# Hybrid decoder step: a bf16 scratch copy of the weights in device memory, and moved steps in the FFN interleave

## The diff under test

A scratch `wb` in device memory holds a bf16 copy of each unit of both layers. GpSimd issues, between the loads into the ring, transfers from device memory to device memory that convert a unit (192 in all, one for each unit of each layer, at most 16 outstanding): two after each of the loads 6 to 27, then one after every third load. A load whose unit was converted at least 12 loads earlier waits for the conversion and reads the bf16 copy; others read the float32 weight as before. The tables `PLACES` of TensorE, ScalarE and VectorE are changed in some places; the rows of stages 2, 3, 5, 6 and 7 are alike, and stages 1 and 4 differ from them.

```diff
@@ -41,6 +41,8 @@
 
 NSLOT = 9
 KORDER = (0, 1, 2, 3, 6, 7, 4, 5)
+NCONV = 16
+CONV_AHEAD = 12
 PIECES = ((0, 8), (8, 8), (16, 6))
 CONV_PARTS = ((0, 10), (10, 20), (20, 31))
 
@@ -187,37 +189,37 @@
 PLACES = {
     "PE": (
@@ -187,37 +189,37 @@
 PLACES = {
     "PE": (
-        "9000230231221401104230c000000203113130220062a000000500000000",
-        "0d000000000000000005000055b100090c2000000c02208a000000500000",
...
+        "9000230231221401104230c000000203113121220062a000000500000000",
+        "0d0000000000000005000055b100090c200000092122008a000000500000",
...
     "ACT": (
-        "900030403030700020404030201030505040402020600503030600000000",
-        "00900000000010101010500070e010009050303030c0040a030302050000",
...
+        "900030403030700020404030201030505040303020600503030600000000",
+        "009000000010101010500070e010009050303030b030020a030302050000",
...
     "DVE": (
-        "0102020207000000000002030a080a020103030a08030000000000000000",
...
+        "01020202070000000002030a080a020103030a0603020000000000000000",
...
@@ -340,6 +342,7 @@
     conf_sT = dout("conf_sT", [128, 2, 2, 16, 30])
     hgrn_sT = dout("hgrn_sT", [128, 2, 16, 2, 64])
     x1_d = nc.dram_tensor("x1", [128, NTILE, 8, W], F32).ap()
+    wb_d = nc.dram_tensor("wb", [2, 96, 128, 1024], BF16).ap()
 
     with ExitStack() as es:
         def sb(name, shape, dt):
@@ -465,10 +468,11 @@
         cpa_out, cpb_out, cpd_out = Tally("cpa_out", 16), Tally("cpb_out", 16), Tally("cpd_out", 16)
         csa_out, csb_out, csd_out = Tally("csa_out", 16), Tally("csb_out", 16), Tally("csd_out", 16)
         hp_out = Tally("hp_out", 16)
+        wb_out = [Tally("wb_out%d" % i, 16) for i in range(NCONV)]
         udx_in = [Tally("udx_in%d" % c, 16) for c in range(2)]
         outs = x_out + hs_out + [cpa_out, cpb_out, cpd_out, csa_out, csb_out, csd_out, hp_out]
         tallies = [pe_done, act_done, dve_done] + w_in_slot + [cst_in, par_in, pw_in, id_in, sa_in, sb_in, sd_in]
-        tallies += [t for b_ in x_in for t in b_] + sh_in + udx_in + outs
+        tallies += [t for b_ in x_in for t in b_] + sh_in + udx_in + wb_out + outs
         mbank, fbank = Banks(PM), Banks(PF)
 
         def unit(*name):
@@ -476,26 +480,47 @@
 
         def wait_unit(pe, *name):
             pe.wait_ge(w_in_slot[slot_of[name]], name)
+
 
 
         def gpsimd(pool):
             pool.dma(PWB[:], pwbd_d).then_inc(pw_in, "pw")
             pool.dma(IDOB[:], ident_d).then_inc(id_in, "id")
             src_of = {"in": w_in_u, "out": w_out_u, "gate": w_gate_u, "up": w_up_u}
-            last = {}
+            row_of = {"in": 0, "out": 20, "gate": 28, "up": 50}
+            todo = [name for l in range(2) for name, slot in units if name[0] == l * NTILE]
+            made, last = {}, {}
+
+            def source(name):
+                l, kind, i = name[0] // NTILE, name[1], name[2]
+                if kind == "down":
+                    k0, nk = PIECES[name[3]]
+                    return w_down_u[l, i, :, k0 * 128:(k0 + nk) * 128], wb_d[l, 72 + 3 * i + name[3], :, 0:nk * 128], nk * 128
+                return src_of[kind][l, i], wb_d[l, row_of[kind] + i], 1024
+
+            def convert(i):
+                n = len(made)
+                src, copy, w = source(todo[n])
+                if n >= NCONV:
+                    pool.wait_ge(wb_out[n % NCONV], ("wb", n - NCONV))
+                pool.dma(copy, src).then_inc(wb_out[n % NCONV], ("wb", n))
+                made[(todo[n][0] // NTILE,) + todo[n][1:]] = (n, i)
+
             for k in range(8):
                 pool.wait_ge(x_in[0][k], ("x", 0))
-            for name, slot in units:
-                l, kind, i = name[0] // NTILE, name[1], name[2]
+            for i, (name, slot) in enumerate(units):
+                src, copy, w = source(name)
+                n, at = made.get((name[0] // NTILE,) + name[1:], (None, 0))
+                if n is not None and i - at >= CONV_AHEAD:
+                    pool.wait_ge(wb_out[n % NCONV], ("wb", n))
+                    src = copy
                 if slot in last:
                     pool.wait_ge(pe_done, ("used", last[slot]))
                 last[slot] = name
-                if kind == "down":
-                    k0, nk = PIECES[name[3]]
-                    src, w = w_down_u[l, i, :, k0 * 128:(k0 + nk) * 128], nk * 128
-                else:
-                    src, w = src_of[kind][l, i], 1024
                 pool.dma(WR[:, slot, 0:w], src).then_inc(w_in_slot[slot], name)
+                for _ in range(2 if 6 <= i < 28 else int(i >= 28 and i % 3 == 0)):
+                    if len(made) < len(todo):
+                        convert(i)
 
 
         def tensor(pe):
```

More of the change, by code:

```diff
@@ L189 @@
         "",
-        "9000230231221401104230c000000203113130220062a000000500000000",
-        "0d000000000000000005000055b100090c2000000c02208a000000500000",
[L192 to L196, removed]
+        "9000230231221401104230c000000203113121220062a000000500000000",
+        "0d0000000000000005000055b100090c200000092122008a000000500000",
+        "0d0000000000000005000055b100090c200000092122008a000000500000",
+        "0d00000000000000050000605b10090c200000092122008a000000500000",
+        "0d0000000000000005000055b100090c200000092122008a000000500000",
+        "0d0000000000000005000055b100090c200000092122008a000000500000",
+        "0d0000000000000005000055b100090c200000092122008a000000500000",
         "090000000000000000000000000000000000000000000000000000000000",
@@ L201 @@
         "",
-        "900030403030700020404030201030505040402020600503030600000000",
-        "00900000000010101010500070e010009050303030c0040a030302050000",
[L204 to L208, removed]
+        "900030403030700020404030201030505040303020600503030600000000",
+        "009000000010101010500070e010009050303030b030020a030302050000",
+        "009000000010101010500070e010009050303030b030020a030302050000",
+        "00900000001010101050008030c0009050303030b030020a030302050000",
+        "009000000010101010500070e010009050303030b030020a030302050000",
+        "009000000010101010500070e010009050303030b030020a030302050000",
+        "009000000010101010500070e010009050303030b030020a030302050000",
         "009000000000000000000000000000000000000000000000000000000000",
@@ L214 @@
         "07030404030402010a00020202010c00020403020b000000000000000000",
-        "0102020207000000000002030a080a020103030a08030000000000000000",
[L216 to L220, removed]
+        "01020202070000000002030a080a020103030a0603020000000000000000",
+        "01020202070000000002030a080a020103030a0603020000000000000000",
+        "0102020207000000000203060b0c020103030a0603020000000000000000",
+        "01020202070000000002030a080a020103030a0603020000000000000000",
+        "01020202070000000002030a080a020103030a0603020000000000000000",
+        "01020202070000000002030a080a020103030a0603020000000000000000",
         "010202020200000000000000000000000000000000000000000000000000",
```

## The program it belongs to

```python
for l in range(DEPTH):                       # DEPTH = 2
    h = rmsnorm(x, norm_mix_pre[l])
    (a_b, a_c, a_u, b_p, c_q, c_f, c_i, c_g, d_a, d_g) = jnp.split(h @ w_in[l], N_BLOCKS, axis=-1)
    ...
    mix = jnp.concatenate([ya, yb, yc, yd], axis=-1) @ w_out[l]
    x = x + rmsnorm(mix, norm_mix_post[l])
    h = rmsnorm(x, norm_ffn_pre[l])
    ff = (jax.nn.silu(h @ w_gate[l]) * (h @ w_up[l])) @ w_down[l]
    x = x + rmsnorm(ff, norm_ffn_post[l])
```

## The kernel as it stood

| | before |
|---|---|
| median of 3 runs | 1888.63 us (1878.65 to 1912.78) |
| the profiled execution's own time | 1889.06 us |
| its span (slowest core) | 1887.5 us |
| spans of the 8 cores | 1861.1 to 1887.5 us |
| granted TensorE clock of the cores | 0.936 to 0.942 |
| TensorE busy | 1679.8 us (89%) |
| VectorE, ScalarE busy | 45%, 42% |
| software DMA queue (weights) | 197.38 MB, 70.6% of 16 engines' span |
| hardware DMA queue (x, states) | 52.60 MB, 9.8% |
| HBM read, written | 416.70 MB, 21.69 MB |

### Its profile

The page is one execution under the profiler, slowest core; times in us unless marked ns, Lnnn a source line. Parts: engine busy times, 40 slices in busy tenths (PEclk is TensorE's granted clock), DMA queues, the critical chain, the costliest instruction groups (busy, mean ns, idle before and its releaser), DMA issues.

```text
span 1887.5 us, 37460 instructions; the slowest of 8 cores (1861.1 to 1887.5 us)
## 1 busy us (share of the span) xinstructions
PE 1679.8 (89%) x14064; PEld 1329.3 (70%) x14064; DVE 841.7 (45%) x1790; ACT 783.8 (42%) x1200; POOL 409.3 (22%) x774
## 2 busy tenths in 40 slices
PE   5587999979899799997999979999899989899996
PEld 3355777857678576885768757687677867678885
DVE  5536453336435255343563435533454335543412
ACT  2543465423643236532355324543255432544212
POOL 2111222212112121221212212122221222212221
PEclk9877999999999898998989989899898999989998
DMA  9644977999669996799858988589885898857994
GB/s 196 112 66 66 153 110 103 135 202 153 103 90 153 176 162 110 114 158 168 141 88 123 174 146 139 87 120 186 145 141 78 129 199 134 144 86 125 184 141 107
DMA packets 147247, 252.37 MB, mean 134 GB/s; under 512 B 20352, under 2 KB 37888, under 8 KB 147072
## 3 DMA queue, kind: packets, MB, share of 16 engines
q0 software_dynamic: 110880, 197.38, 70.6%
q1 hardware_dynamic: 36192, 52.60, 9.8%
HBM read 416.70 MB, written 21.69 MB: 232 GB/s over the span
## 4 chain that ended last, share of the span: by engine, by line
PE 62%; DMA 12%; SPq 8%; ACT 7%; DVE 6%; issue 4%; DVEq 0%; ACTq 0%; POOLq 0%
PE pf L92 36%; PE pm L92 25%; SPq L128 8%; DMA XB<-x 6%; DMA XB<-xT 4%; ACT L98 3%; DVE FFR L101 2%; DMA UDX<-FFR 2%; DVE NTMP L109 2%; ACT TMPF L98 1%; ACT SQM L98 1%; ACT MR L98 1%; DVE ACTB L101 1%; PE pm L95 1%; DMA WR<-w_in_u 0%
## 5 line engine op out<-in xcount | busy, mean ns | idle before, releaser
L92 PE MATMUL pf<-HF,WR 128*128 128x272 bf16 x5632 | 711.4, 287 | 65.5 <-ACT TMPF L98 65.5
L92 PEld LDWEIGHTS pf<-HF,WR 128*128 128x128 bf16 x5632 | 562.2, 101 | 198.5 <-issue 80.3
L92 PE MATMUL pf<-ACTB,WR 128*128 128x272 bf16 x2816 | 330.6, 279 | 0.0
L101 DVE TENSOR_TENSOR ACTB<-pf,TMPF 128x544 bf16<-128x544 f32 x176 | 127.1, 722 | 435.6 <-PE pf L92 312.1
L92 PEld LDWEIGHTS pf<-ACTB,WR 128*128 128x128 bf16 x2816 | 275.5, 98 | 50.6
L92 PE MATMUL pm<-H,WR 128*128 128x272 bf16 x2304 | 285.2, 282 | 17.5 <-DMA WR<-w_in_u 5.7
L92 PEld LDWEIGHTS pm<-H,WR 128*128 128x128 bf16 x2304 | 225.5, 99 | 73.8 <-issue 30.2
L98 ACT ACT_TABLE_LOAD x143 | 183.5, 1283 | 120.1 <-PE pm L92 65.9
L98 ACT ACTIVATE TMPF<-pf 128x544 f32<-128x544 f32 x176 | 109.5, 622 | 257.6 <-PE pf L92 249.3
L128 POOL DMA_DIRECT2D WR<-w_gate_u x176 | 94.8, 539 | 328.7 <-PE pf L92 254.0
L98 ACT ACTIVATE MR<-pm 128x544 f32<-128x544 f32 (+4 forms) x184 | 94.0, 524 | 173.1 <-PE pm L92 172.8
(11 more groups left out here) (116 smaller groups left out, 1358.1 us busy)
## 6 DMA issues: line engine op xcount, KB each, us to landing
WR<-w_gate_u POOLq DMA_DIRECT2D x176, 256.0 KB, 6.8
WR<-w_up_u POOLq DMA_DIRECT2D x176, 256.0 KB, 6.9
WR<-w_in_u POOLq DMA_DIRECT2D x160, 256.0 KB, 5.8
WR<-w_down_u POOLq DMA_DIRECT2D x128, 256.0 KB, 6.1
WR<-w_out_u POOLq DMA_DIRECT2D x64, 256.0 KB, 4.7
WR<-w_down_u POOLq DMA_DIRECT2D x64, 192.0 KB, 6.5
XB<-xT SPq DMA_DIRECT2D x32, 272.0 KB, 14.5
x<-FFR SPq DMA_DIRECT2D x32, 272.0 KB, 22.1
```

The source lines that it names most:

```text
L92: return Ins(self.h and self.h.matmul(out, lhsT=lhsT, rhs=rhs, start=start, stop=stop))
L101: return Ins(self.h and self.h.tensor_tensor(out=out, in0=in0, in1=in1, op=op))
```

## Forecast, written ahead of the run

The matmuls were taken to bound the kernel, TensorE busy 89% of the span. Gains of 24 us, 18 us and about 6 us, less 4 us lost, made net 44 us, so 1845 us, range 1800 to 1890.

## Timing with the edit

Run time went up by 1.1%.

The changed kernel is slower: 1901.72 us median of 6 runs (1896.29 to 1905.28) against 1882.65 us median of 6 runs of the kernel before on the same chip, ratio 1.0107 with a 95% interval of 1.0073 to 1.0142. The profiled execution of the changed kernel took 1905.28 us, span 1903.7 us.

A forecast was written before the change was run, and what follows sets the result against it.

The forecast's parts named there:

- the 44 conversions packed into tile 0 need 77 us of transfer time, where the stretch 47:188 has about 70 us free: 4 us lost: Tile 0's mixer: 77 us of conversions against some 70 us free, if the next two slices leave a half; 4 us lost.
- Faster weight transfers alone are worth nothing; what they crowd out is worth something.: TensorE waited for a weight unit once, 5.7 us; at saturated tile boundaries the next x load delays ScalarE's squares and evacuations.
- The last two boundaries give back about 12 us each: At the last two tile boundaries, idle time and clock together give back about 12 us each, 24 us.
- Four or five earlier ones about 4 us each, 18 us: Four or five earlier tile boundaries gain about 4 us each, 18 us, with three loads and one conversion costing 4.4 against 5.2 us.
- The steps moved within the FFN about 6 us: Within the FFN, the moved steps save about 6 us of the waits for TMPF.
- The transfer time of the weight queue: Software queue: 96 direct loads and 192 conversions at 1.74 us, 672 copies at 0.9 us, make 1105 us, 230 us less.
- The strongest way to the other side: Device-memory copies cost twice a load, tile 0 starves, boundaries up to two thirds of the span slow by 8 us each: 1905 us.

## Review

### Why the prediction was wrong

The forecast was 1845 us, faster; the kernel got slower by 1.1%, 1901.72 us at the median.

**The main cause of the measured outcome.** The change puts 44 conversions behind the loads of the first tile's mixer, in the same queue, where the transfer engines have no time to spare. With the change the first mixer ends (its first HF, the input of the FFN, starts) at 217.6 us instead of 157.0 us, and that loss of 60.6 us is larger than all that the copies give back later, 44.4 us. Three runs show that it is these conversions and their place. With no conversion in the first mixer it ended at 158.2 us (that kernel took 1.0181 of the time before all the same, as copies then came too late: three of its later passes, which read float32 and made copies side by side, took 198.1, 263.7 and 244.9 us instead of 186.3, 238.0 and 225.7 us). With 22 at this place it ended at 193.0 us. With 24 of them some 18 loads later it ended at 156.6 us, and that kernel took 0.9889 (0.9808 to 0.9969) of the time before. There the conversions stand behind the stretch with full transfer engines and also behind the transfers that this mixer waits for; no run parts these two.

**The step that failed: "the 44 conversions packed into tile 0 need 77 us of transfer time, where the stretch 47:188 has about 70 us free: 4 us lost".** The term measured 60.6 us instead of 4 us, and this alone turned the sign. Its arithmetic was off, but little: 77 less 70 is 7, and by its own half for the two later slices (they had 0.59 and 0.53 free) 47:188 has 64 us and the term is 13 us. The price of a conversion was right: I took 1.74 us of all 16 engines, and the packets of a conversion took 1.7 us over the whole kernel, 2.0 us in the first mixer. What failed was to set free time of a stretch against transfers that stand ahead of others in a queue. They are issued from 19.6 us on, while the transfer engines of the kernel before were full until about 62 us; the free time lay behind that. Each load waited for what stood ahead of it: the last of the 28 w_in and w_out units landed at 176.7 us instead of 105.2 us, behind 42 conversions, 1.7 us later for each. The prediction also had no term for the other queue, and this was the larger share: TensorE waited 33.8 us for UDX, the small transfers that spread the input of the wide convolution (1.1 us before), and 24.2 us for weights of w_in (5.7 us before). UDX landed after 29.7 us at the median instead of 5.9 us. The slower clock after these waits cost another 15.6 us of TensorE's time.

Why UDX was held up is read from the traces and not tested: a conversion is 16 packets of 16 KB, of 2.0 us each, where a casting load is packets of 2 KB, of 0.17 us. With at most 4 instead of 16 conversions outstanding UDX still took 24.4 us, so depth was not it.

**"Faster weight transfers alone are worth nothing; what they crowd out is worth something."** For the late passes the traces fit it: in the last full pass the next tile's x landed in 8.6 us, against 17.1 us in the kernel with the new orders alone, and TensorE's idle time in it was 5.0 us against 18.6 us. No run relieved x alone, and a wait of 2.8 us for UDX went too. For the first mixer the premise, that TensorE waits for a weight unit once, was true of the kernel before and not of the changed one.

**"The last two boundaries give back about 12 us each".** Too small. The last three full passes gave 43.3 us together on the slowest core, 35.2 us at the median of the eight cores. Between such a pass and the same one with the new orders alone lay 20.3 us, of which 13.6 us were idle time and 6.7 us the better clock.

**"Four or five earlier ones about 4 us each, 18 us".** They gave 1.1 us, and nothing at the median of the cores. I had reckoned 4.4 us of transfers for three loads and a conversion against 5.2 us for three float32 loads, and that the difference would speed x up; the DMA share of such a pass was 0.76 instead of 0.82, and x landed hardly sooner (18.7 us; 19.8 us at the median in the kernel before). With layer 0 alone converted, two of these passes took 208.6 and 212.1 us instead of 229.1 and 225.2 us: the conversions of layer 1, which stood in these passes, had eaten that gain. Yet those conversions were not bought for nothing: layer 1's last two full passes were shorter by them, 214.6 and 208.6 us against 228.1 and 224.9 us where layer 1 wasn't converted.

**"The steps moved within the FFN about 6 us".** The new orders alone took 0.9989 (0.9960 to 1.0018) of the time: 2 us gained, with anything from 8 us gained to 3 us lost inside the interval. The term is neither shown nor excluded.

**The transfer time of the weight queue** was forecast at 1105 us and measured 1112 us, with a copy at 0.92 us by its packets where 0.9 us was estimated. There were 694 copies and 74 direct loads, where I had 672 and 96; that is small.

**The strongest way to the other side** had the transfers from device memory to device memory cost twice a load, tile 0 starve, the earlier boundaries lose 8 us each, and the time be 1905 us. Tile 0 did starve. That its 1905 us came so near was luck: the software queue moved 13.81 MB in 105.7 us of full time in 20:140, 2.0 us per unit of 0.26 MB, where two queues compete; with one conversion per load it was 1.8 us, and in 20:69 of the kernel before 1.7 us. So a conversion costs about what a casting load does, and of the earlier passes only one got longer by more than 1 us, by 4.3 us.

The sum, then: 60.6 us lost in the first mixer, 1.1 us gained in the next four passes, 43.3 us in the three behind them, 16.2 us longer on the slowest cores; the medians of the runs say 19 us.

### What to carry to other kernels

Work that is to be hidden in free transfer time has to stand, in its queue, where that time is free and where nothing that is needed soon stands behind it. Read the DMA row of the slices at the moment when each issue is made, not as the mean of the stage, and take what is ahead of a needed load as its delay: 1.7 us for each conversion here. Look at the other queues as well, and at the size of the packets that such work brings. A shallower queue of such work didn't help here, since the wait only moved to the engine that issues it. A pass that made copies while it read others was between 4.3 us longer and 6.0 us shorter here, and a pass that only read them some 20 us shorter, so a copy pays once the copying is over.

### What the runs showed of the hardware

The small transfers of one queue were slowed by another queue's conversions, and little by their depth: 24 transfers UDX of 34 KB landed after 29.7 us (median) with 16 conversions outstanding and after 24.4 us with 4. They landed after 6.2 us where the software queue was nearly as busy (78.5% of 20:60 against 88.1% of 20:140), but with casting loads, in packets of 2 KB, instead of conversions, in packets of 16 KB; which property of the conversions does it is not tested. Transfers from device memory to device memory with a cast cost about as much engine time as a casting load into SBUF (1.8 to 2.0 against 1.7 us per 256 KB unit), and the same load without a cast is much cheaper: with copies the DMA share of a whole pass was 0.50 of 208.6 us instead of 0.82 of 228.9 us, for about the same bytes (31.95 and 31.82 MB). The granted clock at the start fell to 0.67 in 50:150 where TensorE waited 3 to 20 us between groups, against 0.80 in 50:100 and 0.72 in 100:150 before, and a unit's matmuls then took 3.4 to 3.8 us instead of 1.9 to 2.0 us.
